# Full-row filter taps, tables fetched in the pool stage, and a second convolution order begun while the first is gated

### Which function is being tuned?

```python
def hyena_filters(L, ...):
    h = sin(f1_freq * (z @ f1_w + f1_b))
    h = sin(f2_freq * (h @ f2_w + f2_b))
    k = (h @ f3_w).reshape(L, 2, 2, 256) * decay        # directions, orders, channels
    return k / (sum(abs(k), axis=0) + 1e-6)

def hyena_mixer(u, ...):                                # u (B, L, 768)
    x1, x2, v = split(short_conv(u, conv_w, conv_b), 3) # width 3, zero padded
    z = v
    for o, gate in enumerate((x1, x2)):
        z = gate * (two_sided_fft_conv(z, k[:, 0, o], k[:, 1, o]) + hy_bias[o] * z)
    return z

def trunk_layer(x, cond, attend, ...):
    h = rms_norm(x, norm1_g) * (1 + scale1) + shift1
    u_pool, u_hy, u_q, u_k, u_v = split(h @ w_in)
    q, k, v = rms_norm(u_q), rms_norm(u_k), u_v         # 8 heads of 64; k and v are outputs too
    y = concat(pool_mixer(u_pool), hyena_mixer(u_hy), attend(q, k, v)) @ w_out
    x = x + gate1 * y
    h = rms_norm(x, norm2_g) * (1 + scale2) + shift2
    return x + gate2 * (square(relu(h @ w_up)) @ w_down), k, v
```

### What does the change do?

Nine edits in one:

- prologue: the taps' product contracts over all 128 rows, with a zeroed half of `w3` per layer, in place of 64; the two multiplies per tile of `ad` become one of 1024 columns against a prepared `rn`, and layer 0's differences go from VectorE to GpSimd;
- attention's bias tables, gains and cached keys for heads 0 to 3 are fetched in the pool stage;
- `vf` and `kn` have three buffers in place of two, and the cached keys' transposes come after the sixth tile;
- the core clears half of its key buffers ahead and half at step 10, and issues its weight loads at steps 5, 13 and 17;
- the convolution's projection uses four PSUM banks in place of two and one accumulator in place of two, whose middle tap is read from SBUF by half rows;
- the room so freed takes two odd tables, loaded during that projection;
- transposes, and the even half of the first two transforms of the second order, run while the first order's odd outputs are gated;
- of eight evacuations of the transposed signal per order ScalarE takes six, in place of four;
- squares of the norms wait tile by tile, not for eight tiles.

The diff, cut to its core:

```diff
-        t1 = [...]; t2 = [...]
+        u12 = [A.at(f"u12{i}", [128, 2, 512], BF16, ...) for i in range(2)]
-        rn = A.s("rn", [128, 1024], BF16)
+        rn = A.s("rn", [128, 4, 512], BF16)
-                    pe.matmul(KB[cb], lhsT=tokens(l, t), rhs=w3[l * 64:(l + 1) * 64, cb * 512:(cb + 1) * 512],
-                              start=True, stop=True).then_inc(kd_mm.h, 1)
+                    pe.matmul(KB[cb], lhsT=tokens(t), rhs=w3[l][:, cb * 512:(cb + 1) * 512], start=True, stop=True).then_inc(kd_mm.h, 1)
...
+            for t in range(16):
+                pool.wait_ge(u_done.h, u_done.at(t + 1))
+                pool.tensor_tensor(out=adt[0][:, 1, t, :], in0=u12[t % 2][:, 0, :], in1=u12[t % 2][:, 1, :],
+                                   op=ALU.subtract).then_inc(ad_sub.h, 1)
...
-                    dve.tensor_tensor(out=u1[:, :], in0=kd[:, t, 0:512], in1=rn[:, 0:512], op=ALU.mult)...
-                    dve.scalar_tensor_tensor(out=u2[:, :], in0=kd[:, t, 512:1024], scalar=sm(C_TAU0 + t),
-                                             in1=rn[:, 512:1024], op0=ALU.mult, op1=ALU.mult)...
-                    dve.tensor_tensor(out=adt[l][:, 0, t, :], in0=u1[:, :], in1=u2[:, :], op=ALU.add)
-                    dve.tensor_tensor(out=adt[l][:, 1, t, :], in0=u1[:, :], in1=u2[:, :], op=ALU.subtract)...
+                    if l == 0 and t >= 2:
+                        dve.wait_ge(ad_sub.h, ad_sub.at(t - 1))
+                    dve.tensor_tensor(out=u[:, :, :], in0=kd[:, t, :].rearrange("p (h c) -> p h c", h=2),
+                                      in1=rn[:, 0:v + 1:v, :], op=ALU.mult).then_inc(u_done.h, 1)
+                    m = dve.tensor_tensor(out=adt[l][:, 0, t, :], in0=u[:, 0, :], in1=u[:, 1, :], op=ALU.add)
+                    if l == 1:
+                        m = dve.tensor_tensor(out=adt[l][:, 1, t, :], in0=u[:, 0, :], in1=u[:, 1, :], op=ALU.subtract)
...
 def pool_phase(l):
+            sp_attn_tables(l, 0, tables)          # gains, four bias tables of 960 KB
+            pool_attn_tables(l, 0, tables)        # cached keys
...
 def attn_phase(l, hh, ypT, tables):
-        kn = [... for i in range(2)]; vf = [... for i in range(2)]
+        kn = [... for i in range(3)]; vf = [... for i in range(3)]
-                if i >= 2:
-                    act.wait_ge(v_st[p2].h, v_st[p2].at(16 * (i // 2)))
-                    act.wait_ge(va_done.h, va_done.at(i - 1))
-                act.copy(out=vf[p2][:, :], in_=VB[p2][:, 0:256]).then_inc(v_ev.h, 1)
+                if i >= 3:
+                    act.wait_ge(v_st[i % 3].h, v_st[i % 3].at(16 * (i // 3)))
+                    act.wait_ge(va_done.h, va_done.at(i - 2))
+                act.copy(out=vf[i % 3][:, :], in_=VB[p2][:, 0:256]).then_inc(v_ev.h, 1)
...
-        n_wn = pool_prefetch("attn", l, 1) if hh == 0 else pool_prefetch("hyena", l)
+                if s in (5, 13, 17):              # in pool_core
+                    if hh == 0:
+                        wn_ld.base += 16 * pool_prefetch("attn", l, 1, ((5, 13, 17).index(s),))
+                    elif s == 5:
+                        wn_ld.base += 16 * pool_prefetch("hyena", l)
...
 def hyena_phase(l, ynaT):
-        acc = [A.s(f"acc{i}", [128, NT], F32) for i in range(2)]
+        acc = A.s("acc", [128, NT], F32)
+        for j in range(2):
+            sp.dma_start(out=fo[j][:, :, :, :], in_=fo_d[j]...).then_inc(fo_ld[j].h, 16)
-                if n >= 2:
-                    pe.wait_ge(hu_ev.h, hu_ev.at(2 * (n - 1)))
+                if n >= 4:
+                    pe.wait_ge(hu_ev.h, hu_ev.at(n - 3))
-                act.copy(out=ust[fc % 2][:, bs], in_=BANKS[b % 2]).then_inc(hu_ev.h, 1)
-                act.activation(out=acc[fc % 2][:, bs], in_=BANKS[b % 2], func=AF.Identity, scale=..., bias=...)
+                act.copy(out=ust[fc % 2][:, bs], in_=BANKS[b]).then_inc(hu_ev.h, 1)
+                if b % 2 == 1:
+                    if fc >= 1 and b == 1:
+                        act.wait_ge(cv_done.h, cv_done.at(fc))
+                    act.wait_ge(hu_ev.h, hu_ev.at(n + 1))
+                    bs = slice((b - 1) * 512, (b + 1) * 512)
+                    act.activation(out=acc[:, bs], in_=ust[fc % 2][:, bs], func=AF.Identity, scale=..., bias=...)
...
             for o in range(2):
+                transposes(o, 0)
+                if o == 1:
+                    forward(1, 0, (0,))
+                    forward(1, 1, (0,))
+                transposes(o, 1)
                 for j in range(8):
-                    forward(o, j)
+                    forward(o, j, (1,) if o == 1 and j < 2 else (0, 1))
...
-    def act_squares(b, ks):
+    def act_squares(b, ks, ready=None):
         for k in ks:
+            if ready is not None:
+                act.wait_ge(ready[0], ready[1] + k)
             i = act.activation(out=hT[:, k, bs], in_=xT[:, k, bs], func=AF.Square)
```

More of the change, by code:

```diff
@@ L273, in prologue @@
         absk = [A.at(f"absk{i}", [128, 1024], BF16, X0 + 57344 + 2048 * i) for i in range(2)]
-        t1 = [A.at(f"t1{i}", [128, 512], BF16, X0 + 57344 + 4096 + 1024 * i) for i in range(2)]
-        t2 = [A.at(f"t2{i}", [128, 512], BF16, X0 + 57344 + 6144 + 1024 * i) for i in range(2)]
+        u12 = [A.at(f"u12{i}", [128, 2, 512], BF16, X0 + 57344 + 4096 + 2048 * i) for i in range(2)]
         tmp = A.at("tmp", [128, NT], F32, HT_OFF)
@@ L291, in prologue @@
         xst = [A.at("xst0", [128, D], F32, rnf_off), A.at("xst1", [128, D], F32, h2_off)]
-        w3 = A.s("w3", [128, 1024], BF16)
+        w3 = [A.s(f"w3{i}", [128, 1024], BF16) for i in range(2)]
         w1 = A.s("w1", [33, 128], F32)
@@ L317, in prologue, with tokens @@
         x_tr, x_ev0, x_ev1 = sig("x_tr"), sig("x_ev0"), sig("x_ev1")
-        def tokens(l, tile):
-            a_ = h2[l * 64:(l + 1) * 64, 256 * (tile % 8) + tile // 8:256 * (tile % 8) + tile // 8 + 1]
-            return bass.AP(tensor=a_.tensor, offset=a_.offset, ap=[[a_.ap[0][0], 64], [2, 128]])
+        def tokens(tile):
+            a_ = h2[:, 256 * (tile % 8) + tile // 8:256 * (tile % 8) + tile // 8 + 1]
+            return bass.AP(tensor=a_.tensor, offset=a_.offset, ap=[[a_.ap[0][0], 128], [2, 128]])
         def sp_prog():
@@ L379, in pool_prog @@
             for l in range(2):
-                pool.dma_start(out=w3[l * 64:(l + 1) * 64, :], in_=f3_w[l]).then_inc(w3_ld.h, 16)
+                pool.dma_start(out=w3[l][l * 64:(l + 1) * 64, :], in_=f3_w[l]).then_inc(w3_ld.h, 16)
             slab(1)
@@ L436, in filters @@
                             pe.wait_ge(ad_done.h, ad_done.at(l * 16 + par * 8 + s_ + 1))
+                        elif n == 1:
+                            pe.wait_ge(ad_sub.h, ad_sub.at(par * 8 + s_ + 1))
                         m = pe.matmul((EB, OB)[par], lhsT=ring[n % NR][:, par * 8 + s_, :],
@@ L510, in scale @@
                 act.wait_ge(rnf_done.h, rnf_done.at(3 * l + 3))
-                act.copy(out=rn[:, :], in_=rnf[:, :]).then_inc(rn_done.h, 1)
+                act.copy(out=rn[:, 0, :], in_=rnf[:, 0:512]).then_inc(rn_done.h, 1)
+                for v in range(2):
+                    act.activation(out=rn[:, 1 + v, :], in_=rnf[:, 512:1024], func=AF.Identity,
+                                   scale=sm(C_TAU0 + v)).then_inc(rn_done.h, 1)
+                act.copy(out=rn[:, 3, :], in_=rnf[:, 512:1024]).then_inc(rn_done.h, 1)
             def filters(n):
@@ L546, in dve_prog @@
             dve.memset(w2[:, :], 0.0).then_inc(w2_zero.h, 1)
+            for l in range(2):
+                dve.memset(w3[l][(1 - l) * 64:(2 - l) * 64, :], 0.0).then_inc(w3_zero.h, 1)
             dve.wait_ge(sg_done.h, sg_done.at(1))
@@ L745, in dve_wout, with attn_tables, sp_attn_tables, pool_attn_tables @@
                                      op0=ALU.mult, op1=ALU.add).then_inc(x_upd.h, 1)
+    EBT_OFF = A.persist + 43200
+    def attn_tables():
+        ebt = [A.at(f"ebt{i}", [128, 60 * 64], BF16, EBT_OFF + 7680 * i) for i in range(4)]
+        o = EBT_OFF + 4 * 7680
+        return (ebt, A.at("kc_tok", [128, 2, 256], BF16, o), A.at("gkrow", [128, 256], F32, o + 1024),
+                A.at("gtmp", [128, 2], F32, o + 2048))
+    def sp_attn_tables(l, hh, tables):
+        ebt, _, gkrow, gtmp = tables
+        sp.dma_start(out=gkrow[:, :], in_=gqk[l, :, 512:768]).then_inc(sig("gk_ld").h, 16)
+        sp.dma_start(out=gtmp[:, :], in_=gcol[l]).then_inc(sig("gt_ld").h, 16)
+        for hl in range(4):
+            sp.dma_start(out=ebt[hl][:, :], in_=bias_d[l, hh * 4 + hl]).then_inc(sig(f"ebt_ld{hl}").h, 16)
+    def pool_attn_tables(l, hh, tables):
+        kc_tok = tables[1]
+        pool.dma_start(out=kc_tok[:, :, :],
+                       in_=cachek[l].rearrange("(t p) c -> p t c", p=128)[:, :, hh * 256:(hh + 1) * 256]
+                       ).then_inc(sig("kc_ld").h, 16)
     def pool_phase(l):
@@ L755, in pool_phase @@
         pooledT = A.s("pooledT", [128, 2, NT], BF16)
+        tables = attn_tables()
```

(150 more changed lines are left out.)

62 lines of the change are left out of this document (27 added, 35 removed).

### Where does the old version spend its time?

One profiled execution on the slowest core, in us unless ns is written; L12 is line 12 of the kernel. 1 busy time (PEld: TensorE's weight loads), 2 busy tenths in 40 slices (PEclk: granted clock), 3 DMA queues, 4 the chain that ended last, 5 costly groups with the idle time before them and its releaser, 6 DMA issues.

```text
span 2505.6 us, 38746 instructions; the slowest of 8 cores (2473.7 to 2505.6 us)
## 1 busy us (share of the span) xinstructions
PE 2081.2 (83%) x12625; PEld 1075.6 (43%) x12832; DVE 1175.4 (47%) x1853; ACT 893.5 (36%) x1568; POOL 748.0 (30%) x980
## 2 busy tenths in 40 slices
PE   4486767788788788999999777886877889999997
PEld 1133435445445533444444354444455334444444
DVE  4747433574657666213031535756577653030213
ACT  2141444745850017120302647568501170202121
POOL 1034231523503223251614014325032242515230
PEclk8598978898898899999999988998898899999999
DMA  9355825618235554554441043131255503222203
GB/s 177 46 159 168 237 93 121 102 19 177 38 93 161 174 106 72 86 76 68 68 68 18 1 114 83 18 129 35 96 168 170 121 2 51 34 43 42 34 1 134
DMA packets 155572, 225.72 MB, mean 90 GB/s; under 512 B 10067, under 2 KB 125523, under 8 KB 154451
## 3 DMA queue, kind: packets, MB, share of 16 engines
q0 software_dynamic: 86272, 74.79, 21.0%
q1 hardware_dynamic: 69108, 148.44, 18.5%
HBM read 256.04 MB, written 41.94 MB: 119 GB/s over the span
## 4 chain that ended last, share of the span: by engine, by line
PE 59%; DVE 13%; DMA 11%; ACT 7%; issue 7%; POOL 1%; SPq 1%; ACTq 1%; DVEq 0%; POOLq 0%
PE psG L1807 9%; PE psG L1788 9%; PE psO L1807 4%; PE psS L1807 4%; PE psS L1788 4%; PE psO L1788 4%; DMA vout<-vf 4%; PE psG L1336 3%; PE psG L437 2%; DMA wm<-w_mod 2%; DVE uk L1574 2%; ACT PT L1220 2%; PE psS L1495 2%; DMA xst<-x_in 2%; PE psG L781 1%
## 5 line engine op out<-in xcount | busy, mean ns | idle before, releaser
L1700 POOL TENSOR_TENSOR act<-rl 128x512 bf16<-128x512 bf16 x256 | 274.3, 1074 | 256.6 <-ACT rl L1824 256.3
L1885 DVE SCALAR_TENSOR_TENSOR xT<-psG,modv,xT 128x512 f32<-128x512 f32 x128 | 96.0, 751 | 517.6 <-PE psG L1807 517.6
L1824 ACT ACTIVATE rl<-psG 128x512 bf16<-128x512 f32 x128 | 76.3, 596 | 462.9 <-PE psG L1788 459.8
L1788 PE MATMUL psG<-hT,wr 128*128 128x512 bf16 x1001 | 231.4, 381 | 1.2
L1807 PE MATMUL psG<-act,wr 128*128 128x512 bf16 x1002 | 230.1, 379 | 1.2
L437 PE MATMUL psG<-ad,fw 128*128 128x512 bf16 x498 | 133.7, 419 | 67.6 <-DVE ad L607 35.8
L1788 PEld LDWEIGHTS psG<-hT,wr 128*128 128x128 bf16 x1024 | 100.8, 98 | 122.7 <-issue 3.4
L1807 PEld LDWEIGHTS psG<-act,wr 128*128 128x128 bf16 x1024 | 100.2, 98 | 120.8
L1245 DVE TENSOR_TENSOR PT<-PT,ebt 128x576 bf16<-128x576 bf16 (+7 forms) x256 | 114.5, 464 | 63.4 <-ACT PT L1220 54.9
L703 DVE SCALAR_TENSOR_TENSOR tmpn<-xT,modA,rstd 128x512 f32<-128x512 f32 x128 | 108.0, 886 | 67.7 <-ACT hT L711 40.5
L958 PE MATMUL psS<-wnext,hT 128*128 128x512 bf16 x488 | 127.8, 406 | 8.5 <-ACTq L206 4.2
(11 more groups left out here) (252 smaller groups left out, 3810.5 us busy)
## 6 DMA issues: line engine op xcount, KB each, us to landing
fw<-fwd SPq DMA_DIRECT2D x32, 512.0 KB, 4.4
khat<-kst SPq DMA_DIRECT2D x64, 256.0 KB, 4.5
fo<-fo SPq DMA_DIRECT2D x32, 512.0 KB, 5.7
kb<-khat SPq DMA_DIRECT2D x32, 512.0 KB, 4.5
io<-io SPq DMA_DIRECT2D x64, 256.0 KB, 4.0
wr<-w_up POOLq DMA_DIRECT2D x16, 1024.0 KB, 10.5
wr<-w_down POOLq DMA_DIRECT2D x16, 1024.0 KB, 9.1
ebt<-biasbank SPq DMA_DIRECT2D x16, 960.0 KB, 12.7
```

The costliest lines, as they stand in the source:

```text
L1700: pool.tensor_tensor(out=actv[:, fc, b * 512:(b + 1) * 512], in0=rl[g % 2][:, :], in1=rl[g % 2][:, :], op=ALU.mult).then_inc(sq_done.h, 1)
L1788: m = pe.matmul(BANKS[n % 4], lhsT=wts[fc // 4][:, k, (fc % 4) * 128:(fc % 4 + 1) * 128], rhs=hT[:, k, b * 512:(b + 1) * 512], start=(k == ...
L1824: act.activation(out=rl[g % 2][:, :], in_=BANKS[g % 4], func=AF.Relu).then_inc(relu_done.h, 1)
L1885: dve.scalar_tensor_tensor(out=xT[:, dc, bs], in0=BANKS[n % 4], scalar=modv[:, l, 40 + dc:41 + dc], in1=xT[:, dc, bs], op0=ALU.mult, op1=A ...
```

### How long did it take before?

| what | value |
|---|---|
| time, median of 3 runs | 2495.16 us (2493.64 to 2539.92) |
| the profiled execution: its time, its span | 2507.03 us, 2505.6 us |
| spans of the 8 cores | 2473.7 to 2505.6 us, granted TensorE clock 0.921 to 0.928 |
| TensorE matmul busy | 2081.2 us (83%) |
| VectorE, ScalarE, GpSimd busy | 1175.4, 893.5, 748.0 us |
| chain of waits, by engine | PE 59%, DVE 13%, DMA 11%, ACT 7%, issue 7% |
| the longest DMA line of that chain | vout<-vf, 4% |

### What happened to the run time?

Run time went down by 1.4%.

The changed kernel takes 2465.08 us (median; 2499.11 before): 0.9863 of the time before, 95% interval 0.9825 to 0.9902, so about 34 us less.

What follows compares the result with a forecast made beforehand. No single engine was taken to bound the kernel; TensorE held 59% of the chain of waits. Terms +25 - 14 - 27 - 8 - 9 - 9 - 4 = -46 gave 2449 us, 8 times in 10 between 2415 and 2484.

Steps and rivals of the forecast that it cites:

- the single accumulator: Hyena projection: one accumulator puts VectorE's and ScalarE's passes in series, 9.5 us a block against 6.9; +25 us in all.
- the early odd tables: Convolution's orders: freed room takes the first odd tables, loaded during the projection, so a wait goes; -14 us over both layers.
- the attention projections: Attention's projection stages: tables fetched earlier and a third buffer end waits for stores; -12 us in the first, -15 over three others.
- the prologue: Prologue: full-row taps, with GpSimd's subtracts returning most of what the merged multiply saves; -8 us.
- the start of the second order: Convolution's orders: the second order begun early; -9 us.
- the way into attention's core: Attention core's start: no longer behind three prefetch issues (2.68 us) and six memsets; -9 us.
- the squares: Norms' squares, waited for tile by tile; -4 us.
- a wait of 17.21 us: TensorE-led chain of waits in the convolution: the wait, today also covering the transposes, goes; -14 us with the second layer's little.
- The rival: Whole kernel: about 2497 us if TensorE and ScalarE hold attention and subtracts lengthen the prologue 6 us; no separate chance given.
- the subtracts on GpSimd: Prologue: VectorE's add takes 0.43 us alone, 1.30 beside GpSimd, so the subtracts return most of the merged multiply's saving.

### Why the prediction came out right, and where it was off

I forecast 2449 us within 2415 to 2484, a gain of 46 us; measured were 2465, a gain of 34. One step failed outright, two terms were mis-sized in opposite directions, and one gain was not in the sum. By stage, in the traces: the single accumulator +24.4 (forecast +25), the early odd tables 0 (-14), the attention projections -19.2 (-27), the prologue -8.6 (-8), the start of the second order -9.2 (-9), the way into attention's core -15.5 (-9), the squares -2.7 (-4), and a gain nobody planned -5.6: -36 in all. That the sum lies so near is in part luck, and a range of 69 us asked little.

The main causes of the outcome are two. The attention projections, with the way into the core behind them, won 34.6 us in the trace; loading the first four heads' tables late again gave 11.4 us of that back, and two buffers for v and k in place of three gave back 9.8. The convolution's projection lost 24.4 us to its single accumulator: with two accumulators again it fell from 61.1 and 60.8 us to 49.3 and 49.7, and the kernel to 2443.9 us, 0.977 of the kernel before.

Point by point:

- *One accumulator makes VectorE's and ScalarE's passes serial, 9.5 us a block, +25 us in all.* Right: 9.14 us, +24.4. Moving two copies of 0.59 us out of the loop brought it to 7.96 us, 9.14 less the two copies, and the projection to 56.1 us, as a serial loop has it.
- *The room buys the first odd tables, and a wait of 17.21 us goes, -14 us.* This is the step that failed: in the kernel with two accumulators, which loads them late again, the orders took 161.4 and 161.5 us, against 162.5 and 161.1 with early loading, so the early tables are worth nothing that shows. I had read the 17.21 us piece of the chain of waits as the first table's load. The timeline of that core before the change shows otherwise. First the loads of tables, as issued:

```profile
743.36 0.33 SPq L1427 DMA_DIRECT2D fo<-fo  x1
...
744.21 0.42 SPq L1427 DMA_DIRECT2D fo<-fo  x1
...
746.71 0.45 SPq L1427 DMA_DIRECT2D fo<-fo  x1
```

  and then TensorE's transforms, with the idle time ahead of each in brackets:

```profile
748.56 3.62 PE L1470 MATMUL psS<-zt,tab 128*128 128x256 bf16 x16
751.97 1.96 PE L1470 MATMUL psS<-zt,fo 128*128 128x256 bf16 x16
754.54 1.91 PE L1470 MATMUL psS<-zt,tab 128*128 128x256 bf16 x16 [0.61 <-DMA fo<-fo]
756.28 1.91 PE L1470 MATMUL psS<-zt,fo 128*128 128x256 bf16 x16
764.17 3.57 PE L1470 MATMUL psS<-zt,tab 128*128 128x256 bf16 x16 [5.98 <-DMA fo<-fo]
```

  The load that starts at 746.71 is the third table's, and the change does not load that one early. It ran beside two whole transforms, and TensorE waited 5.98 us at its end, not 17.21; for the first two tables it waited 0.61 us. Only this core, the slowest, and core 1 were held up there at all: VectorE came to its next transform 4.4 and 1.6 us late. And the first tables held nobody up: before the change, the first evacuation of a transform came 9.6 to 12.1 us into the stage on all eight cores, after it 9.3 to 11.0.
- *The second order, begun early: -9 us.* The turn from the first order to the second won just that, 16.1 to 11.5 us in each layer. But with the second order begun late again the turn took 13.4 and 13.5 us, so the early start is 3.9 of the 9.2 us. The rest came with the new split of the evacuations and the new order of the gating, which were not tried alone.
- So the orders won 14.8 us where I had 23, and the other 5.6 us came from a step that I had not planned. They lie in the loops of transforms: from VectorE's first sum to its eighth 45.1, 44.8, 44.6 and 44.8 us before, 43.2, 43.8, 43.2 and 43.5 after, and the same with late tables. VectorE sets the pace there, and a transform takes it 6.52 us before and 6.33 after. The difference lies between its two multiplications by the filter. Core 1, timeline of VectorE, before and after:

```profile
787.54 2.22 DVE L1574 TENSOR_TENSOR uk<-xpm,kb 128x1024 f32<-128x1024 f32 x1
789.87 1.23 DVE L1577 TENSOR_TENSOR xpm<-xpm,kb 128x1024 f32<-128x1024 f32 x1
```

```profile
760.20 2.23 DVE L1664 TENSOR_TENSOR uk<-xpm,kb 128x1024 f32<-128x1024 f32 x1
762.35 1.21 DVE L1667 TENSOR_TENSOR xpm<-xpm,kb 128x1024 f32<-128x1024 f32 x1
```

  Before, the second begins 0.10 us after the end of the first, after the change 0.08 us ahead of it, in all 32 transforms of all eight cores: 32 times 0.18 us are 5.8. Between the two stands a wait for the first one's count on the semaphore `u_done`. The changed prologue counts its 32 merged multiplies on a semaphore of the same name and does not allow for them in what the orders wait for, so that there this wait is always met beforehand. No run put the wait back alone.
- *Attention projections and the way into the core, -27 and -9 us.* The sum is right, 34.6 of 36, but its parts were not: the projections proper, up to the end of the last product, won 19.2 us, and the way from there to the core's first product 15.5 (12.5, 11.7, 12.8 and 11.4 us before, 7.4, 7.5, 8.7 and 9.3 after). The two errors cancel. The tables and the third buffer account for the first part by their own runs. The second was not put back in a run, but the trace shows what left the way: GpSimd's three weight issues and six clearings before, three clearings after (timeline of GpSimd, core 0; the core's first product starts at 476.54 and 452.36 us):

```profile
471.66 2.68 POOL L243 DMA_DIRECT2D wnext<-w_in  x3 [2.38 <-SPq L209]
474.38 1.67 POOL L1136 MEMSET KZ<- 64x256 bf16 x6
```

```profile
450.58 0.81 POOL L1183 MEMSET KZ<- 64x256 bf16 x3 [2.17 <-SPq L209]
```

- *The rival, no faster at about 2497 us, if TensorE and ScalarE hold the attention stages and the subtracts lengthen the prologue by 6 us.* Neither happened: those stages won 34.6 us and the prologue 8.6. With the 27 at nothing and the prologue at +6 its own terms give 2490 us, not 2497.
- *Prologue -8 us, with nothing from the subtracts on GpSimd.* Right in size: -8.6, give or take the 3 us by which the prologue differs between kernels that share it. The full-row taps alone are 6 us of it; with 64 rows again the prologue took 361.7 us in place of 355.5. The subtracts on GpSimd win nothing because the two engines slow each other. VectorE's merged multiply takes 0.69 us alone and 1.64 beside GpSimd (timeline of core 0 after, the first tile's multiply and then a later tile):

```profile
88.82 0.69 DVE L619 TENSOR_TENSOR u<-kd,rn 128x1024 bf16<-128x1024 bf16 x1 [1.43 <-ACT rn L522]
...
97.97 0.43 DVE L622 TENSOR_TENSOR ad<-u 128x512 bf16<-128x512 bf16 x1
98.01 1.40 POOL L390 TENSOR_TENSOR ad<-u 128x512 bf16<-128x512 bf16 x1 [0.69 <-DVE u L619]
98.31 1.64 DVE L619 TENSOR_TENSOR u<-kd,rn 128x1024 bf16<-128x1024 bf16 x1
```

  The tiles of layer 0 come every 2.09 us, against 1.86 before. The Trainium skill, page "SBUF — State Buffer", section "SBUF: two separate sides", says that VectorE and GpSimd share a pair of ports as an exclusive lock for a whole instruction, also for a VectorE operation with two SBUF inputs against a GpSimd operation that reads SBUF; this trace agrees, 1.64 us against 0.69.
- *Squares tile by tile, -4 us.* -2.7, nearly all in layer 0, where the next layer's norm follows the MLP.

### What carries over to other kernels?

A buffer taken from a pipeline must be paid for before it is spent elsewhere: write down the loop that the missing buffer closes, sum it by rows, and hold it against the engine that set the pace before. And a long DMA piece on the chain of waits is not time to be won: look up in the timeline which load it is, when it was issued, and how long the engine that needed it stood idle at its end. When a loop gets shorter, compare the gaps between its instructions before giving a reason: here some 5.6 us came from a wait that two stages' use of one semaphore name had emptied.

### What did the runs show of the hardware?

A clock that differs with the rows of a product was not expected: over 18 us of the taps, products over 64 rows left TensorE at a granted clock of 0.50 (1.2 GHz) on all eight cores, though it was busy for 16.0 to 18.0 us; the same products over 128 rows, half of them zeros, ran at a mean of 0.85 to 0.90, and the stretch from the first tap to the first reciprocal fell from 40.6 to 34.0 us. The Trainium skill, page "TensorE: Matmul & The Clock Gate", section "What's actually happening", says that activity releases the throttle and ties it to how busy the engine has been; here, on core 1, the profile's busy time was the larger one, 18.00 us against 13.45, where the clock was the lower. The two are not independent: a product of the taps took 607 ns there with 64 rows and 377 with 128 (medians).

The price of a wait between two instructions of VectorE shows too: with VectorE waiting for the count of its own multiplication, the next one began 0.10 us after its end, and with the wait already met 0.08 us ahead of it.
